# ScalarE's split of three weight strips moved behind its other work of the step, and a constant table fetched in four pieces

## The chip, the cores and the metric

One NeuronCore of a Trainium2 chip runs the whole program. The metric is the time of one execution on the device, in microseconds (us); the time of a kernel is the median of its runs. "The profiled execution" is one more run of the same program, taken with the hardware profiler.

Engines are named as in the profile: PE is TensorE (PEld its weight loads), DVE is VectorE, ACT is ScalarE, POOL is GpSimd, SP is the engine that issues most DMAs.

## What is computed

Two transformer blocks run one behind the other on 256 tokens of width 1024 (plus 16 meta tokens in the first), in float32. Only a part of the second block matters here. Cut to that:

```python
h = x                                     # second block, 256 tokens
proj = rmsnorm(h, norm_mix_w) @ w_in      # a, b, rq, rk, rv, rg
u = a * sigmoid(b)
y = causal depthwise conv of u, 31 taps, 512 channels, + conv_b
y_conv = silu(layernorm(y) * ln_w + ln_b)
# retention, 8 heads, chunks of 64: rotary on rq and rk
scores = (q k^T) * decay[head]            # decay: the constant table of the change
y_ret = silu(rg) * groupnorm(scores v + cross-chunk part) * gn_w
h = h + concat(y_conv, y_ret) @ w_out     # "wo2" in the kernel
k, v = split(rmsnorm(mem, norm_mem_w) @ xkv_w)   # 256 memory rows; k is "memk" in the kernel
h = h + cross_attention(rmsnorm(h) @ xq_w, k, v) @ xo_w
h = h + mlp(rmsnorm(h));  out = rmsnorm(h)
```

## The kernel before, in words

**Strips.** All weights lie in DRAM as strips. A strip is 128 output columns of a weight matrix, as 8 tiles (11 for two phases) of 128 rows each: one DMA of 512 KB on SP's queue into `raw`, a ring of four slots (`RING = 4`). To come near float32 accuracy with PE's faster fp32r format, each strip is split in two: ACT writes the rounded high half `whi` (`split_hi`, line 374), DVE the rest `wlo = raw - whi` (`split_lo`, line 385). PE then does three matmuls for each tile (lines 407 to 409 in `strip`; lines 1719 to 1721 in `pe_phases`). ACT and DVE split a strip three steps ahead of its use (`LEAD = 3`). SP may load a slot again as soon as DVE's half of its last strip is done.

**Phases.** The phases follow each other as one list of strips (`PHASES`), and every engine has its own program over them, ordered by hand and held together by semaphores. Each engine works strictly in its own order: what stands behind a waiting instruction waits too.

**The stretch around the change.** `pe_mixb`, `act_mixb` and `dve_mixb` go through 28 steps `q`. Steps 0 to 19 multiply the projection strips ("mixb"). Steps 20 to 27 are the memory key steps: they multiply the 8 strips of "memk". Those strips are *plain*: PE multiplies them as float32, straight out of `raw` (line 1362), and nobody splits them. So a slot that holds one is free only when PE has finished the step, and it is then that SP asks for the strip of four steps later.

In each step `act_mixb` first calls `split_hi` for the strip of step `q + 3`. In steps 17 to 24 that strip is plain and the call writes no instruction. In steps 25, 26 and 27 it is the first, second and third strip of wo2. Behind it come the other works of the step, if it has any: parts of the retention (`act_retention`: line 1555 writes the high half of one of four tiles of the retention's result, `z_hi`), and the copy of PE's result out of PSUM (`act_mixb_copy`, line 1515, `km<-bank` in the memory key steps).

DVE has in the same steps the taps of the depthwise convolution (`conv_taps`, line 1569, 124 in all, seven a step from step 20 on), parts of the retention (`dve_retention`: line 1683 makes the tile that line 1555 rounds, line 1693 takes its low half and waits for `z_hi`), and from step 22 on its half of the split behind the taps. The convolution is followed by a layer norm, cut in steps counted from step 27 (`LN0 = 27`):

- in step 26, behind the last taps: DVE sums the four tiles of the convolution (lines 1613, 1615);
- in step 27: PE sums them over the channels (line 1400). PE's wait there stands behind its last memk strip and ahead of all of wo2;
- in the first step of wo2: DVE subtracts the mean (line 1619), ACT squares (line 1521), behind its split of the fourth wo2 strip;
- behind the second strip of wo2: PE sums the squares (line 422); DVE has summed them by tile (lines 1624, 1626);
- halfway through the third strip: PE spreads the inverse root over the tokens (line 429); ACT and DVE finish the norm, and DVE's line 1637 writes the low halves that PE needs from the fifth strip on.

**The table.** `decay` is a constant of 128 x 8 x 384 float32 values, 1.5 MB, one slice of 384 for each head. POOL fetches it with one DMA on its own queue once PE is through with step 5 (`pe_done >= sc + 6`). It is read by DVE in four places, two heads at a time (line 1671, index `u` = 0 to 3), in steps 14, 16, 18 and 20; the first of them waits for `decay_in`.

**Rotary.** In steps 9 to 12 PE multiplies one of four tiles of the rotary part with a swap matrix (line 1379). From the third tile on it waits for DVE's work on the tile two before (`rot_step`, lines 1592 to 1595), and each time for ACT's copy of the tile (line 1515, `qr<-bank`), which stands in ACT's order behind a split.

Of the kernel before, what the change touches and what calls it, by code (L numbers as in the profile page):

```python
# [43 lines left out]
HEADS = 8  # L44
# [11 lines left out]
LEAD = 3  # L56
# [45 lines left out]
def build(nc, io):  # L102
# [12 lines left out]
    with ctx:  # L115
        def sem(name):
            return ctx.enter_context(nc.semaphore(name))
# [4 lines left out]
        def place(name, shape, dt=F32, at=None):  # L122

            size = int(np.prod(shape[1:])) * 4
            size = (size + 31) // 32 * 32
            where = top[0] if at is None else at[0]
            t = nc.alloc_sbuf_tensor_at(name, shape, dt, offset=where)
            if at is None:
                top[0] += size
            else:  # L130
                at[0] += size
                assert at[0] <= nc.sbuf_usable_end, (name, at[0])
            return t
# [101 lines left out]
        decay = place("decay", [P, HEADS, 384], F32, at)  # L235
# [28 lines left out]
        pe_done = sem("pe_done")  # L264
# [33 lines left out]
        decay_in, mem_in, glu_zero = sem("decay_in"), sem("mem_in"), sem("glu_zero")  # L298
# [36 lines left out]
        def gain(n, m):  # L335
            return gains[:, n * KT + m:n * KT + m + 1] if isinstance(m, int) else gains[:, bass.ds(m + n * KT, 1)]
# [25 lines left out]
        def split_hi(act, c0, per, i, j):  # L362


            static = isinstance(i, int)
            c = c0 + per * i + j
            if static and (c >= C or c in plain):
                return
            s = (c if static else c0 + j) % RING
            tiles = sizes[c] if static else sizes[c0 + per + j]  # L370
            act.wait_ge(w_in[s], (c // RING + 1) * 16 if static else (per // RING * i + ((c0 + j) // RING + 1)) * 16)
            if not (static and c < RING):
                act.wait_ge(pe_done, c - (RING - 1))
            nc.scalar.activation(whi[:, s, 0:tiles * P], raw[:, s, 0:tiles * P], ACT.Copy).then_inc(w_hi, 1)  # L374
# [154 lines left out]
        def act_norm(act, n, full):  # L529

            act_root(act, n, full)
            if n != N_FINAL:
                act_rstd(act, n, full)
# [798 lines left out]
        sc, sgrp = first["mixb"]  # L1332
# [123 lines left out]

        def act_mixb(act):
            for q in range(STEPS):
                split_hi(act, sc, 1, q, LEAD)
                if q == 0:  # L1460
                    act_norm(act, N_MIXB, False)
                if q == 1:

                    act.wait_ge(angle_step, ANGLE_STEPS)
                    nc.scalar.activation(sinv[:, :], angle[:, :], ACT.Sin).then_inc(cs_act, 1)
                    nc.scalar.activation(cosv[:, :], angle[:, :], ACT.Sin, scale=0.5).then_inc(cs_act, 1)
                if q in (ROWS0, ROWS0 + 1):
                    b = q - ROWS0
                    act.wait_ge(rows_in, 16)
                    nc.scalar.activation(vmem[:, b, :], vmem[:, b, :], ACT.Square,  # L1470
                                         accum_out=msum[:, b:b + 1]).then_inc(m_sq, 1)
                if MEM0 <= q < MEM0 + KT:
                    e = q - MEM0
                    if e == 0:
                        act.wait_ge(mem_in, 16)
                    nc.scalar.activation(mem[:, e, :], mem[:, e, :], ACT.Copy, scale=gain(N_MEM, e)).then_inc(m_scaled, 1)
                if q < 8 and q % 2 == 0:
                    act.wait_ge(acc_free, sgrp + q + 1)
                    nc.scalar.activation(sg[:, 0:NX], tg[:, 0:NX], ACT.Sigmoid).then_inc(cb_sig, 1)
                if q == 13:  # L1480
                    act.wait_ge(m_sq, 2)
                    nc.scalar.activation(col_root[:, 0, 0:2], msum[:, :], ACT.Sqrt, bias=epsc[:, 0:1],
                                         scale=1.0 / D).then_inc(m_sd, 1)
                if RV + 2 <= q < RV + 6:
                    t = q - 2 - RV
                    act.wait_ge(rv_tr, t + 1)
                    for b in range(2):
                        nc.scalar.activation(v2[:, b, t * P:(t + 1) * P], ps[3][:, NX + b * P:NX + (b + 1) * P],
                                             ACT.Copy, scale=inv[:, b:b + 1]).then_inc(rv_copied, 1)
                if q == 15:  # L1490
                    act.wait_ge(m_bc, 1)
                    nc.scalar.activation(memr[:, :], ps[7][:, 0:NX], ACT.Copy).then_inc(m_r, 1)
                if 17 <= q < 21:
                    act.wait_ge(acc_free, sgrp + q)
                    src = tg if q % 2 else tu
                    nc.scalar.activation(rg[:, q - 17, :], src[:, 0:NX], ACT.Silu).then_inc(rg_done, 1)
                if q >= RET0:
                    act_retention(act, q - RET0)
                act_layer_norm(act, q - LN0)
                if 8 <= q < RV:  # L1500
                    act_mixb_copy(act, q, qr[:, q - 8, :])
                if RV <= q < RV + 4:
                    if q == RV + 1:
                        act.wait_ge(glu_done, 4)
                    if q >= RV + 2:
                        act.wait_ge(rv_tr, q - RV - 1)
                    act_mixb_copy(act, q, (tu if q % 2 else tg)[:, 0:NX])
                if q >= 20:
                    act_mixb_copy(act, q, km[:, q - 20, :])

        def act_mixb_copy(act, q, dst):

            act.wait_ge(pe_done, sc + q + 1)
            act.wait_ge(acc_free, sgrp + q)
            nc.scalar.activation(dst, ps[banks[sgrp + q]][:, 0:NX], ACT.Copy).then_inc(acc_free, 1)
# [55 lines left out]
        def dve_mixb(dve):  # L1571
            for q in range(STEPS):
# [26 lines left out]
                if q >= RET0:  # L1599
                    dve_retention(dve, q - RET0)  # L1600
# [61 lines left out]
        def dve_retention(dve, r):  # L1662
            if r % 2 == 1 and r // 2 < HEADS // 2:
                u = r // 2
                if u == 0:
                    dve.wait_ge(decay_in, 16)
                else:
                    dve.wait_ge(ry_mm, u)
                dve.wait_ge(ra_mm, u + 1)
                for half in range(2):  # L1670
                    nc.vector.tensor_tensor(amat[:, half, :], ps[4 + half][:, 0:384], decay[:, 2 * u + half, :],
                                            ALU.mult).then_inc(ra_dec, 1)
            if r >= 6 and r % 2 == 0 and (r - 6) // 2 < 4:
                t = (r - 6) // 2
                dve.wait_ge(ry_copied, t + 1)
                dve.wait_ge(gn_bc, t + 1)
                nc.vector.scalar_tensor_tensor(csq[:, t, :], csq[:, t, :], vecs[:, V_GNW + t:V_GNW + t + 1],
                                               ps[7][:, NX:512], ALU.mult, ALU.mult).then_inc(gn_n, 1)
                dve.wait_ge(gn_n, t + 1)
                dve.wait_ge(rg_done, t + 1)  # L1680
                if t >= 2:
                    dve.wait_ge(z_lo, t - 1)
                nc.vector.tensor_tensor(zt[:, t % 2, :], csq[:, t, :], rg[:, t, :], ALU.mult).then_inc(gn_z, 1)
            if r >= 4 and r % 2 == 0 and (r - 4) // 2 < 4:
                t = (r - 4) // 2
                dve.wait_ge(gn_sd, t + 1)
                if t:
                    dve.wait_ge(gn_bc, t)
                nc.vector.reciprocal(col_inv[:, 1, :], col_root[:, 1, :]).then_inc(gn_r, 1)
            if r >= 7 and r % 2 == 1 and (r - 7) // 2 < 4:  # L1690
                t = (r - 7) // 2
                dve.wait_ge(z_hi, t + 1)
                nc.vector.tensor_tensor(oz2[:, t, 1, :], zt[:, t % 2, :], oz2[:, t, 0, :], ALU.subtract).then_inc(z_lo, 1)
# [402 lines left out]
        def _(pool):  # L2096
# [85 lines left out]
            pool.dma_start(vmem[:, :, :], io["mem_rows"]).then_inc(rows_in, 16)  # L2182
            pool.wait_ge(pe_done, sc + 3)
            pool.dma_start(mem[:, :, :], io["mem"]).then_inc(mem_in, 16)
            pool.wait_ge(pe_done, sc + 6)
            pool.dma_start(decay[:, :, :], io["decay"]).then_inc(decay_in, 16)

        @block.scalar
        def _(act):
# [31 lines left out]
            act_ff_in(act, "f2in", N_F2, NX)  # L2221
            act_residual(act, "f2out", N_MIXB, False, 2)
            act_mixb(act)
            act_wo2(act)
            act_xattn(act)
# [202 lines left out]
```

## Time and profile before

| | us |
|---|---|
| median of 3 runs | 988.0 |
| lowest and highest run | 987.85 and 991.9 |
| the profiled execution, its own time | 990.79 |
| the profiled execution, span from the first to the last instruction | 989.0 |

The profile gives for each engine the time in which it was busy, what it waited for, and the instructions in order of time. PE was busy for 974.1 us of the span (98%), DVE for 689.0 (70%), ACT for 514.0 (52%), POOL for 47.1 (5%). Times in the rows are counted from the span's start. The granted clock is a share of PE's full 2.4 GHz: 0.50 is 1.2 GHz.

### The profile page before, as it was taken

The page shows a single profiled execution, that of the slowest core. Times are in us where ns is not written, and L with a number is a line of the kernel's source. Part 1 is how long each engine was busy: PE and PEld are TensorE (multiplying, and loading weights), DVE is VectorE, ACT ScalarE, POOL GpSimd, SP SyncE. Part 2 cuts the span into 40 slices and gives each one's busy share as a digit, 9 for nine tenths or more (in the row PEclk, how much of TensorE's full clock was granted, in tenths as well). Part 3 has the DMA queues.
Part 4 walks back from the last instruction along what each step waited for, and adds up shares of the span by engine and source line. Part 5 has one row for each costly group of instructions (what it writes and reads, how often), then busy time and mean ns, then how long its engine had stood idle before and what let it go on. Part 6 is the DMA issues. An engine that isn't in the chain of part 4 may idle for free.

```text
span 989.0 us, 19893 instructions
## 1 busy us (share of the span) xinstructions
PE 974.1 (98%) x7355; PEld 923.3 (93%) x7355; DVE 689.0 (70%) x1231; ACT 514.0 (52%) x829; POOL 47.1 (5%) x74
## 2 busy tenths in 40 slices
PE   8999999999999999999999999998999999999997
PEld 8999999999988898999998899987998999998886
DVE  5766665546688778867666559998785398885553
ACT  6544454455465665655454456642765365554441
POOL 4600000011220000000000000000000000000000
PEclk9999999999999999999999999999999999999998
DMA  7555565436753344555566557414545345555551
GB/s 264 192 172 182 175 229 177 155 126 174 203 160 121 106 170 172 195 188 190 183 211 213 180 171 276 150 65 159 182 150 170 129 149 200 184 190 192 177 191 58
DMA packets 46540, 171.39 MB, mean 173 GB/s; under 512 B 5770, under 2 KB 6690, under 8 KB 46032
## 3 DMA queue, kind: packets, MB, share of 16 engines
q1 hardware_dynamic: 44352, 163.20, 48.8%
q0 software_dynamic: 1984, 7.34, 2.7%
q8 instruction: 40, 0.66, 0.3%
q14 instruction: 20, 0.16, 0.1%
q10 hardware_dynamic: 144, 0.03, 0.0%
HBM read 169.47 MB, written 1.75 MB: 173 GB/s over the span
## 4 chain that ended last, share of the span: by engine, by line
PE 91%; DVE 4%; DMA 2%; ACT 2%; issue 1%; SPq 0%; DVEq 0%; ACTq 0%
PE bank L407 20%; PE bank L408 20%; PE bank L409 20%; PE bank L411 11%; PE bank L412 6%; PE bank L1362 2%; PE bank L1719 1%; PE bank L1721 1%; PE bank L1720 1%; DMA raw<-in_w_mixb 1%; DVE wlo L385 1%; PE bank L1811 1%; PE bank L1812 1%; PE bank L1813 1%; PE bank L1911 1%
## 5 line engine op out<-in xcount | busy, mean ns | idle before, releaser
L407 PE MATMUL bank<-x,whi 128*128 128x256 f32 (+1 forms) x1464 | 418.6, 286 | 2.5 <-DVE x L515 2.5
L408 PE MATMUL bank<-x,whi 128*128 128x256 f32 (+1 forms) x1464 | 415.0, 283 | 0.0
L409 PE MATMUL bank<-x,wlo 128*128 128x256 f32 (+1 forms) x1464 | 413.4, 282 | 0.0
L385 DVE TENSOR_TENSOR wlo<-raw,whi 128x1024 fp32r<-128x1024 f32 (+1 forms) x285 | 359.6, 1265 | 38.2 <-ACT whi L374 38.1
L374 ACT ACTIVATE whi<-raw 128x1024 fp32r<-128x1024 f32 (+1 forms) x285 | 309.2, 1087 | 108.7 <-PE bank L409 42.6
L407 PEld LDWEIGHTS bank<-x,whi 128*128 128x128 f32 x1464 | 275.2, 188 | 11.1 <-issue 4.1
L409 PEld LDWEIGHTS bank<-x,wlo 128*128 128x128 f32 x1464 | 275.8, 188 | 0.0
L408 PEld LDWEIGHTS bank<-x,whi 128*128 128x128 f32 x1464 | 275.0, 188 | 0.3
L411 PE MATMUL bank<-hid,whi 128*128 128x512 f32 x400 | 141.4, 396 | 0.0
L412 PE MATMUL bank<-hid,wlo 128*128 128x256 f32 x400 | 112.8, 282 | 0.0
L411 PEld LDWEIGHTS bank<-hid,whi 128*128 128x128 f32 x400 | 75.2, 188 | 18.2
L412 PEld LDWEIGHTS bank<-hid,wlo 128*128 128x128 f32 x400 | 75.1, 188 | 0.0
L495 ACT ACTIVATE x<-res,gains 128x256 fp32r<-128x256 f32 (+2 forms) x48 | 24.2, 511 | 75.7 <-DVE res L788 38.9
L662 ACT ACTIVATE hid<-hd 128x272 f32 (+3 forms) x44 | 18.7, 424 | 86.2 <-DVE hd L697 86.2
L407 PE MATMUL bank<-hid,whi 128*128 128x272 f32 (+1 forms) x208 | 59.6, 287 | 0.0
L409 PE MATMUL bank<-hid,wlo 128*128 128x272 f32 (+1 forms) x208 | 59.5, 286 | 0.0
L408 PE MATMUL bank<-hid,whi 128*128 128x272 f32 (+1 forms) x208 | 59.4, 286 | 0.0
L1569 DVE SCALAR_TENSOR_TENSOR cy<-glu,convw,cy 128x256 f32<-128x256 f32 x120 | 49.3, 476 | 0.0
L785 DVE SCALAR_TENSOR_TENSOR res<-bank,res 128x256 f32<-128x256 f32 (+1 forms) x23 | 9.7, 422 | 50.2 <-PE bank L412 50.2
L694 DVE TENSOR_TENSOR tu<-bank,rstd 128x272 f32<-128x272 f32 (+1 forms) x44 | 19.0, 431 | 36.6 <-PE bank L409 36.6
L690 DVE TENSOR_TENSOR tg<-bank,rstd 128x272 f32<-128x272 f32 (+1 forms) x44 | 19.0, 432 | 30.1 <-PE bank L409 28.9
L408 PEld LDWEIGHTS bank<-hid,whi 128*128 128x128 f32 x208 | 39.3, 189 | 0.0
(291 smaller groups left out, 1221.6 us busy)
## 6 DMA issues: line engine op xcount, KB each, us to landing
raw<-in_w_f2in SPq DMA_DIRECT2D x44, 512.0 KB, 3.4
raw<-in_w_f1in SPq DMA_DIRECT2D x42, 512.0 KB, 3.4
raw<-in_w_mix SPq DMA_DIRECT2D x35, 512.0 KB, 3.8
raw<-in_w_up SPq DMA_DIRECT2D x32, 512.0 KB, 4.3
raw<-in_w_down SPq DMA_DIRECT2D x32, 512.0 KB, 4.4
raw<-in_w_f1out SPq DMA_DIRECT2D x16, 704.0 KB, 4.0
raw<-in_w_f2out SPq DMA_DIRECT2D x16, 704.0 KB, 4.2
raw<-in_w_mixb SPq DMA_DIRECT2D x20, 512.0 KB, 3.5
```

The costliest lines, as they stand in the source:

```text
L374: nc.scalar.activation(whi[:, s, 0:tiles * P], raw[:, s, 0:tiles * P], ACT.Copy).then_inc(w_hi, 1)
L385: nc.vector.tensor_tensor(wlo[:, s, 0:tiles * P], raw[:, s, 0:tiles * P], whi[:, s, 0:tiles * P], ALU.subtract).then_inc(w_lo, 1)
L407: nc.tensor.matmul(out, whi[:, s, w], hi, start=first, stop=False)
L408: nc.tensor.matmul(out, whi[:, s, w], lo, start=False, stop=False)
L409: mm = nc.tensor.matmul(out, wlo[:, s, w], hi, start=False, stop=last)
L411: nc.tensor.matmul(out, whi[:, s, w], both, start=first, stop=False)
L412: mm = nc.tensor.matmul(out[:, 0:NX], wlo[:, s, w], hi, start=False, stop=last)
L495: nc.scalar.activation(x_tile(0, m, full), res_tile(m, full), ACT.Copy, scale=gain(n, m)).then_inc(x_hi, 1)
L690: nc.vector.tensor_tensor(tg[:, 0:width], out, rstd[:, 0:width], ALU.mult).then_inc(acc_free, 1)
L694: nc.vector.tensor_tensor(tu[:, 0:width], out, rstd[:, 0:width], ALU.mult).then_inc(acc_free, 1)
L1362: mm = nc.tensor.matmul(out[:, 0:NX], raw[:, s, t * P:(t + 1) * P], mem[:, t, :], start=t == 0, stop=t == KT - 1)
L1569: nc.vector.scalar_tensor_tensor(cy[:, t, :], src, w, cy[:, t, :], ALU.mult, ALU.add).then_inc(conv_step, 1)
```

## The change

Two edits. In `act_mixb` the call of `split_hi` stands first in a step only up to step 19; from step 20 on it stands last, behind the retention's works and the copy of the step. And the table `decay` is fetched by four DMAs of two heads each (384 KB), the first where the single one was, each later one two steps further on and not before the piece ahead of it has landed; each of DVE's four readers waits for its own piece.

```diff
         def act_mixb(act):
             for q in range(STEPS):
-                split_hi(act, sc, 1, q, LEAD)
+                if q < 20:
+                    split_hi(act, sc, 1, q, LEAD)
...
                 if q >= 20:
                     act_mixb_copy(act, q, km[:, q - 20, :])
+                    split_hi(act, sc, 1, q, LEAD)
...
                 u = r // 2
-                if u == 0:
-                    dve.wait_ge(decay_in, 16)
-                else:
+                dve.wait_ge(decay_in, 16 * u + 16)
+                if u:
                     dve.wait_ge(ry_mm, u)
                 dve.wait_ge(ra_mm, u + 1)
...
-            pool.wait_ge(pe_done, sc + 6)
-            pool.dma_start(decay[:, :, :], io["decay"]).then_inc(decay_in, 16)
+            for u in range(HEADS // 2):
+                pool.wait_ge(pe_done, sc + 6 + 2 * u)
+                if u:
+                    pool.wait_ge(decay_in, 16 * u)
+                pool.dma_start(decay[:, 2 * u:2 * u + 2, :], io["decay"][:, 2 * u:2 * u + 2, :]).then_inc(decay_in, 16)
```

ACT, steps 24 to 27 and the first step of wo2, before. `whi<-raw` is a split (its `w_in3` to `w_in2` are the landings of strips 1 to 4 of wo2), `oz_108<-zt` the high half of a retention tile, `km<-bank` the copy of a memory key tile, `csq<-cy` the squares of the layer norm:

```order
L1555 ACTIVATE oz_108<-zt 128x256 [waits gn_z]
L1515 ACTIVATE km<-bank 128x256 [waits acc_free,pe_done]
L374 ACTIVATE whi<-raw 128x1024 [waits pe_done,w_in3]
L1515 ACTIVATE km<-bank 128x256 [waits acc_free,pe_done]
L374 ACTIVATE whi<-raw 128x1024 [waits pe_done,w_in0]
L1555 ACTIVATE oz_108<-zt 128x256 [waits gn_z]
L1515 ACTIVATE km<-bank 128x256 [waits acc_free,pe_done]
L374 ACTIVATE whi<-raw 128x1024 [waits pe_done,w_in1]
L1515 ACTIVATE km<-bank 128x256 [waits acc_free,pe_done]
L374 ACTIVATE whi<-raw 128x1024 [waits pe_done,w_in2]
L1521 ACTIVATE csq<-cy 128x512 [waits ln_cen] x2
```

The same place with the change (its first `km<-bank` row stands for two, those of steps 24 and 25):

```order
L1557 ACTIVATE oz_108<-zt 128x256 [waits gn_z]
L1517 ACTIVATE km<-bank 128x256 [waits acc_free,pe_done] x2
L374 ACTIVATE whi<-raw 128x1024 [waits pe_done,w_in3]
L1557 ACTIVATE oz_108<-zt 128x256 [waits gn_z]
L1517 ACTIVATE km<-bank 128x256 [waits acc_free,pe_done]
L374 ACTIVATE whi<-raw 128x1024 [waits pe_done,w_in0]
L1517 ACTIVATE km<-bank 128x256 [waits acc_free,pe_done]
L374 ACTIVATE whi<-raw 128x1024 [waits pe_done,w_in1]
L374 ACTIVATE whi<-raw 128x1024 [waits pe_done,w_in2]
L1523 ACTIVATE csq<-cy 128x512 [waits ln_cen] x2
```

The first wo2 split has moved behind one copy, the second behind the last retention tile and a copy, the third behind a copy; the fourth split and the squares stand where they stood.

POOL, the end of its program, before:

```order
L2181 MEMSET glu 128x4x30 [waits pe_done]
L2182 DMA vmem<-in_mem_rows 128x2048
L2184 DMA mem<-in_mem 128x2048 [waits pe_done]
L2186 DMA decay<-in_decay 128x3072 [waits pe_done]
L115 UNCONDITIONAL_BRANCH
```

And with the change:

```order
L2182 MEMSET glu 128x4x30 [waits pe_done]
L2183 DMA vmem<-in_mem_rows 128x2048
L2185 DMA mem<-in_mem 128x2048 [waits pe_done]
L2190 DMA decay<-in_decay 128x768 [waits pe_done]
L2190 DMA decay<-in_decay 128x768 [waits decay_in,pe_done] x3
```

The table's DMAs are the last instructions of POOL in both; nothing stands behind them.

## Rows read from the trace of the kernel before

**Rows 1.** The page: busy time of PE, and engines' shares of the chain ending last.

```profile
PE 974.1 (98%) x7355; PEld 923.3 (93%) x7355; DVE 689.0 (70%) x1231; ACT 514.0 (52%) x829; POOL 47.1 (5%) x74
...
PE 91%; DVE 4%; DMA 2%; ACT 2%; issue 1%; SPq 0%; DVEq 0%; ACTq 0%
```

**Rows 2.** PE's waits, whole span: releaser, us in total, times, longest.

```profile
PE bank L1400 <- DVE csq L1615: 2.7, 1, 2.7
PE bank L407 <- DVE x L515: 2.5, 5, 1.1
```

**Rows 3.** Timeline of PE: start us, us, what, count [idle before <-releaser].

```profile
689.37 0.70 PE L1400 MATMUL bank<-csq,ones 128*128 128x256 f32 x2 [2.73 <-DVE csq L1615]
...
697.09 0.50 PE L422 MATMUL bank<-ones,csq 128*128 128x1 f32 x4
...
703.42 0.28 PE L1719 MATMUL bank<-oz,whi 128*128 128x256 f32 x1
```

**Rows 4.** PE by stretches: length, busy (count), granted clock, DMA share, GB/s.

```profile
4.00:8.00 4.00, 2.86 (x21) 1.00 0.96 306
...
611.00:614.00 3.00, 2.25 (x18) 1.00 0.74 266
...
690.20:693.60 3.40, 3.40 (x18) 0.50 0.65 214
```

**Rows 5.** Timeline of ACT, steps 25 to 27 and first wo2 step.

```profile
679.00 1.06 ACT L374 ACTIVATE whi<-raw 128x1024 fp32r<-128x1024 f32 x1 [3.08 <-DMA raw<-in_w_wo]
679.97 0.37 ACT L1515 ACTIVATE km<-bank 128x256 f32<-128x256 f32 x1
683.55 1.06 ACT L374 ACTIVATE whi<-raw 128x1024 fp32r<-128x1024 f32 x1 [3.21 <-DMA raw<-in_w_wo]
684.51 0.40 ACT L1555 ACTIVATE oz<-zt 128x256 fp32r<-128x256 f32 x1
...
690.20 1.06 ACT L374 ACTIVATE whi<-raw 128x1024 fp32r<-128x1024 f32 x1 [2.29 <-DMA raw<-in_w_wo]
692.23 1.23 ACT L1521 ACTIVATE csq<-cy 128x512 f32<-128x512 f32 x2 [0.97 <-DVE cy L1619]
```

**Rows 6.** Timeline of DVE, step 25 to the third wo2 step.

```profile
676.72 0.42 DVE L1683 TENSOR_TENSOR zt<-csq,rg 128x256 f32<-128x256 f32 x1
...
680.09 1.23 DVE L385 TENSOR_TENSOR wlo<-raw,whi 128x1024 fp32r<-128x1024 f32 x1 [0.18 <-ACT whi L374]
684.94 0.42 DVE L1693 TENSOR_TENSOR oz<-zt,oz 128x256 fp32r<-128x256 f32 x1 [3.62 <-ACT oz L1555]
...
693.84 0.68 DVE L1624 TENSOR_TENSOR csq<-csq 128x512 f32<-128x512 f32 x1
694.56 0.43 DVE L1626 TENSOR_TENSOR csq<-csq 128x256 f32<-128x256 f32 x1
...
702.35 1.43 DVE L1637 TENSOR_TENSOR oz<-cy,oz 128x256 fp32r<-128x256 f32 x4 [0.91 <-ACT oz L1535]
```

**Rows 7.** Chain of waits, step 26: start us, us, what (a DMA from its issue).

```profile
679.77 3.75 DMA raw<-in_w_wo
```

**Rows 8.** The table's DMA and two strips' DMAs beside it (three views).

```profile
DMA to landing us min/median/max: 10.2/10.2/10.2
...
602.37 9.53 DMA raw<-in_w_mixb
...
L2076 SPq DMA_DIRECT2D raw<-in_w_mixb x1: 333/333/333, 608.9 to 608.9; - x1
```

**Rows 9.** Timeline of ACT, step 8.

```profile
611.92 1.06 ACT L374 ACTIVATE whi<-raw 128x1024 fp32r<-128x1024 f32 x1 [2.97 <-DMA raw<-in_w_mixb]
```

**Rows 10.** Timeline of PE, first and third rotary matmul.

```profile
613.31 0.70 PE L1379 MATMUL bank<-qr,swap 128*128 128x256 f32 x2 [0.76 <-ACT qr L1515]
...
620.11 0.67 PE L1379 MATMUL bank<-qr,swap 128*128 128x256 f32 x2
```

**Rows 11.** Timeline of DVE, rotary work that the third rotary matmul waits for.

```profile
619.55 0.41 DVE L1593 TENSOR_TENSOR hd<-bank,sinv 128x256 f32<-128x256 f32 x1
```

## The prediction

> **What bounds the kernel now.** First the page's busy times and the chain that ended last [rows 1]: PE is busy for 98% of the span and makes 91% of the chain. So an edit on ACT, DVE or a DMA queue counts only where PE waits for it. The second view is therefore PE's waits over the whole span [rows 2]: the largest is one wait of 2.7 us at line 1400, the first sum of the layer norm, for DVE. It stands at the end of the memory key steps, where the change is made.
>
> Third, the timelines around it. PE has finished its last memory key strip at 689.37 - 2.73 = 686.64 and resumes at 689.37 [rows 3]. DVE is late because it sat idle for 3.62 us before line 1693 at 684.94, until ACT had written the high half of the last retention tile [rows 6]. ACT wrote it at 684.51, though its input had been there since 676.72 + 0.42 = 677.14 [rows 5, 6]. In between ACT stood at the split of wo2's second strip, which had not landed: 3.21 us of waiting, up to 683.55 [rows 5]. A split that is due three strips later was queued ahead of work that is due now.
>
> Fourth, the clock. Right behind PE's wait the granted clock is 0.50 (1.2 GHz) from 690.20 to 693.60, for 18 matmuls [rows 4]. PE's wait thus costs twice: 2.73 us of standing, and about half of 3.40 us, 1.70 us, at the lower level. Other gaps left the clock at 1.00: in 4 to 8 us PE is busy 2.86 of 4 us, with one gap of 1.1 us [rows 2, 4], and in 611 to 614 us there is one of 0.76 us [rows 4, 10].
>
> **The split behind the other work.** Three splits move, with no instruction added; SP's loads stay where they are, since SP waits for PE and DVE and not for ACT. I follow them with whole durations from the rows; neighbours overlap by some 0.1 us, so the sums err to the late side.
>
> Step 25. SP issued the second wo2 strip at 679.77 [rows 7], on PE's end of that step, so the copy can start at 679.80. It takes 0.37, the split behind it 1.06 [rows 5]: it ends at 681.23 instead of 680.06. DVE's half takes 1.23 [rows 6] and ends at 682.46.
>
> Step 26. ACT's rounding of the retention tile now comes first, right behind that split: 681.23 + 0.40 [rows 5] = 681.63. DVE is free at 682.46 and does not wait. Line 1693 starts at 682.46 instead of 684.94: **2.48 us earlier**. Everything from there to PE's line 1400 is DVE's own work in a row (low half, seven taps, two sums), so PE resumes at 689.37 - 2.48 = 686.89. Some 0.25 us of its wait are left, or less.
>
> The clock: a gap of 0.25 us is far below the 0.76 and 1.1 us that left it alone, so I take back the whole **1.70 us**.
>
> Where the wait goes. PE now runs into the next part of the same layer norm, line 422 behind the second wo2 strip, which it reached at 697.09 without a wait [rows 3]. From line 1400 to there it took 7.72 us, less 1.70 at full clock 6.02, so it arrives at 686.89 + 6.02 = 692.91. But the squares stand behind ACT's split of wo2's fourth strip, which starts at 690.20 when that strip lands, 2.29 us of waiting [rows 5], and its load is tied to PE's last memory key strip, which does not move. The split ends at 691.26, the squares (1.23 [rows 5]) at 692.49, DVE's two sums (693.84 to 694.99, 1.15 [rows 6]) at 693.64, PE goes on at 693.69. A **new wait of 0.78 us**. DVE is no later than that: its third split and the mean's subtraction come before.
>
> The other two moved splits cost nothing. The second starts where it did, at its landing (683.55 [rows 5]). The third ends some 0.4 us later, behind a copy; its strip is multiplied only at 693.7. Behind line 422 the chain of the norm and PE's strips move alike: DVE's low halves for the fifth strip start at 702.35 [rows 6], PE's fifth strip at 703.42 [rows 3], and the chain loses no work in between. From there PE carries the lead to the end.
>
> Sum: 2.48 + 1.70 - 0.78 = **3.40 us** gained, which is the same as 697.09 - 693.69. Bounds: the new wait lies between 0 (a strip that lands early) and the 0.78, the clock's part between 0 and 1.70, the first wait's between 2.48 and 2.73.
>
> A rule to weigh against the clock's part. The row shows 18 slow matmuls and I count all of them. The Trainium skill, TensorE: Matmul & The Clock Gate (Part 1), says that the number of slow matmuls varies from run to run of the same kernel, and gives 6, 11 and 14 as counts at a kernel's start. With 6 here the part would be a third, about 0.57 us, and the sum 2.27 us (985.7 us); the one trace here can't show such a variation, and I stay with the row.
>
> **The table in four pieces.** The single DMA of 1.5 MB took 10.2 us, and a weight strip issued beside it at 602.37 took 9.53 us to land [rows 8]. ACT stood 2.97 us for that strip [rows 9], its copy behind the split came late, and PE waited 0.76 us for the copy before the first rotary matmul [rows 10]. With a first piece of a quarter the size the strip should land before ACT asks, at 608.95, and this wait goes. Yet I count it as **0**: the third rotary matmul, at 620.11 [rows 10], waits for DVE's line 1593, which ends at 619.55 + 0.41 = 619.96 [rows 11], and DVE is never idle between the two places, whatever ACT does. PE would come 0.76 us earlier and stand there instead. Bounds: 0 and 0.76. The waits of DVE for its pieces cost nothing: the last is issued some 20 us after the first and read in step 20, more than 30 us later still. Nothing stands behind these DMAs on POOL's queue.
>
> **The numbers.** The durations come from the profiled execution, whose own time is 990.79 us, 1.8 above its span and 2.8 above the median of the runs; with the change it should take 987.4. Against the median: 988.0 - 3.4 = **984.6 us**. About 0.5%, 4.9 us, is what a measurement of this kernel can tell from no change, so the likeliest outcome counts as the same.
>
> **The rivals.**
>
> *More is gained (0.14).* The new wait does not arise, because the fourth strip lands early, or the table's 0.76 us reach the end, because DVE's rotary work comes earlier too. Against it: the loads are tied to PE in both traces, and DVE's work has no gap to close. For it: nothing in the rows excludes a faster landing. The time: 988.0 - 3.40 - 0.78 = 983.8, with both 983.1, and with the whole 2.73 us of the first wait 982.8.
>
> *The clock falls all the same (0.14).* The new gap of 0.78 us, or what is left of the first, brings the clock to 0.50 for another 3.40 us. Against it stand the gaps of 0.76 and 1.1 us at a granted clock of 1.00; for it, that both came after other work than this. Then 1.70 us are lost: 986.3.
>
> *The edit doesn't do what it says (0.05).* DVE's wait is put down to ACT's line 1555, but another semaphore ends it, and it stays. Against it: DVE starts at 684.94, right behind the end of that instruction. Then nothing changes, 988.0.
>
> *Slower (0.05).* The pieces crowd the weight strips. Instead of one long transfer there are four, spread over steps 6 to 12, and each falls on a strip. Take the strip issued at 608.86 [rows 8]: it must be split, and the copy behind the split done, by PE's third rotary matmul at 620.11. Back from there, 0.4 for the copy and 1.06 for the split, it must land by about 618.6. So the mechanism decides only from a flight of 9.8 us on, and each us above that is a us of PE; it has to reach 9.8 + 3.4 = 13.2 us to eat the gain. The longest flight here, beside the whole table, is 9.53 us. At half as long again, 14.3 us, the kernel would take 988.0 - 3.4 + 4.5 = 989.1; twice over, 993.6. The Trainium skill, DMA: Bandwidth & Descriptors (Bandwidth), speaks against the edit here: batch DMAs to 1 MiB or more, and the pieces of 384 KB fall below that.
>
> The forecast itself has 0.62.
>
> **Range and chances.** 982.8 (the rival with all of the gains) to 987.2 (the clock's loss and some of a run's scatter; the three runs of before span 4 us). Faster by over 0.5%, below 983.1, needs the first rival in full or a lucky median: 0.12. Slower by over 0.5%: 0.03. Within 0.5%: 0.85.
>
> **What would show it.** Right: ACT's copy ahead of the split in step 25; DVE at line 1693 with no wait for ACT, at about 682.5; PE's wait at line 1400 below 0.3 us; a granted clock of 1.00 through the first wo2 strip; a new wait of about 0.8 us at line 422 for DVE; the wait before the first rotary matmul gone and one as long before the third. Wrong: a granted clock of 0.50 anywhere between 686 and 700 us; ACT waiting for a projection strip in steps 8 to 13; a PE wait at line 1400 of a microsecond or more; or a wait at the fifth wo2 strip.

## The result and the profile after

| | before | after |
|---|---|---|
| median, us | 990.88 (20 runs, 987.85 to 993.55) | 987.79 (20 runs, 986.01 to 989.15) |
| the profiled execution, us | 990.79 | 987.84 |
| its span, us | 989.0 | 986.0 |

The ratio is 0.9969, with a 95% interval of 0.9961 to 0.9977: 3.1 us faster (2.3 to 3.9), within the 0.5% that the prediction called the same. The gain was forecast as 3.4 us. The time was forecast as 984.6 us and came out at 987.8, outside the range, since the kernel before takes 990.9 us (median of 20 runs) and not the 988.0 of its first three runs.

PE's waits in the changed kernel, longest in total first (releaser, us in total, times, longest):

```profile
PE bank L407 <- DVE x L515: 1.8, 4, 1.2
...
PE bank L1379 <- DVE hd L1595: 1.0, 1, 1.0
PE bank L422 <- DVE csq L1628: 0.7, 1, 0.7
```

The wait at line 1400 [rows 2] is gone from the whole list, of which three lines are shown. Two of the changed kernel's waits are new, both for DVE: 1.0 us at line 1379 and 0.7 us at line 422. The timeline of ACT and then that of DVE show how the first went; all times in this trace lie 1.3 us late against those of before, for a reason told below:

```profile
681.10 0.38 ACT L1517 ACTIVATE km<-bank 128x256 f32<-128x256 f32 x1 [3.85 <-PE bank L1362]
681.38 1.05 ACT L374 ACTIVATE whi<-raw 128x1024 fp32r<-128x1024 f32 x1
682.32 0.41 ACT L1557 ACTIVATE oz<-zt 128x256 fp32r<-128x256 f32 x1
684.55 0.38 ACT L1517 ACTIVATE km<-bank 128x256 f32<-128x256 f32 x1 [1.82 <-PE bank L1362]
...
691.64 1.06 ACT L374 ACTIVATE whi<-raw 128x1024 fp32r<-128x1024 f32 x1 [2.30 <-DMA raw<-in_w_wo]
```

```profile
682.46 1.22 DVE L385 TENSOR_TENSOR wlo<-raw,whi 128x1024 fp32r<-128x1024 f32 x1 [1.22 <-ACT whi L374]
683.60 0.42 DVE L1694 TENSOR_TENSOR oz<-zt,oz 128x256 fp32r<-128x256 f32 x1
...
692.73 1.23 DVE L385 TENSOR_TENSOR wlo<-raw,whi 128x1024 fp32r<-128x1024 f32 x1 [0.94 <-ACT whi L374]
693.87 0.69 DVE L1626 TENSOR_TENSOR csq<-csq 128x512 f32<-128x512 f32 x1
694.59 0.42 DVE L1628 TENSOR_TENSOR csq<-csq 128x256 f32<-128x256 f32 x1
```

The copy, the split, then the retention tile, with no stop between them. DVE's low half (line 1694 now) follows its split without the 3.62 us of [rows 6]. What is left is the wait for wo2's fourth strip (2.30 us on ACT), as in [rows 5]. PE in the same stretch, and a window with its length, PE's busy time (count), the granted clock, the DMA share and GB/s:

```profile
688.02 0.70 PE L1400 MATMUL bank<-csq,ones 128*128 128x256 f32 x2
695.07 0.61 PE L422 MATMUL bank<-ones,csq 128*128 128x1 f32 x4 [0.69 <-DVE csq L1628]
```

```profile
688.00:695.00 7.00, 6.35 (x50) 1.00 0.82 293
```

There is no wait at line 1400 and a new one of 0.69 us at line 422, and the clock does not fall: it is 1.00 from 6 to 980 us. At the rotary matmuls (first and third), the other part of the change:

```profile
613.73 0.60 PE L1379 MATMUL bank<-qr,swap 128*128 128x256 f32 x2
...
621.44 0.67 PE L1379 MATMUL bank<-qr,swap 128*128 128x256 f32 x2 [1.04 <-DVE hd L1595]
```

The wait of [rows 10] has moved from the first to the third. The pieces land in 3.6 to 6.0 us instead of 10.2. Of the prediction's signs of being wrong one appeared: ACT waited 1.18 us for a projection strip at 615.49. PE's second rotary matmul, behind it, came without a wait, so it cost nothing here.

### The profile page after: what moved, and what is told of

Read it like the earlier page. It is cut to its first block, busy times and chain, and to the rows that moved or that the text cites. A ratio compares the mean times of both kernels' runs of the same rounds, so it can differ in the third digit from the quotient of the medians.

```text
span 986.0 us, 19899 instructions
## 1 busy us (share of the span) xinstructions
PE 973.5 (99%) x7355; PEld 923.5 (94%) x7355; DVE 688.7 (70%) x1231; ACT 513.7 (52%) x829; POOL 48.7 (5%) x77
## 4 chain that ended last, share of the span: by engine, by line
PE 90%; DVE 5%; ACT 2%; issue 1%; DMA 1%; SPq 0%; DVEq 0%; ACTq 0%
PE bank L407 20%; PE bank L408 20%; PE bank L409 19%; PE bank L411 11%; PE bank L412 6%; PE bank L1362 3%; DVE wlo L385 2%; PE bank L1720 1%; PE bank L1722 1%; PE bank L1721 1%; DVE cy L1571 1%; PE bank L1812 1%; PE bank L1813 1%; PE bank L1814 1%; ACT whi L374 1%
## 5 line engine op out<-in xcount | busy, mean ns | idle before, releaser
L407 PEld LDWEIGHTS bank<-x,whi 128*128 128x128 f32 x1464 | 276.1, 189 | 10.3 <-issue 5.2
```

The source lines that it names most:

```text
L407: nc.tensor.matmul(out, whi[:, s, w], hi, start=first, stop=False)
```

## The experiments

Each was run beside the kernel before on one chip; the ratio is to its runs there. The medians of before in the three groups were 991.07, 991.02 and 990.61 us. The runs of one program span 2 to 8 us, so effects below about 1 us are read from the traces instead. For that, four times between PE instructions that every program has, taken from the timelines: **A** from the 150th PE instruction ahead of the first rotary matmul to the third rotary matmul, **B** from the first memory key matmul to line 1400, **C** from line 1400 to line 422, **Sum** from A's start to the last matmuls of the phase xo (the output projection of the cross-attention). "Table" is the time in which the first or only piece landed. Each trace is one execution. All times are us.

| | ratio (95%) | A | B | C | Sum | table |
|---|---|---|---|---|---|---|
| before | 1 | 25.4 | 35.70 | 7.72 | 203.9 | 10.2 |
| before, again | 0.9996 (0.9986 to 1.0005) | 25.4 | 35.67 | 7.75 | 203.8 | 10.3 |
| the change | 0.9969 (0.9961 to 0.9977) | 25.4 | 33.03 | 7.04 | 200.6 | 6.0 |
| split only | 0.9971 (0.9958 to 0.9983) | 26.2 | 33.03 | 7.14 | 201.3 | 11.2 |
| table only | 0.9992 (0.9980 to 1.0004) | 25.4 | 35.62 | 6.19 | 202.3 | 5.9 |
| fillers | 0.9992 (0.9979 to 1.0004) | 25.6 | 35.71 | 6.19 | 202.3 | 10.6 |
| step 26 only | 0.9966 (0.9953 to 0.9979) | 28.9 | 32.81 | 7.43 | 204.1 | 12.3 |
| norm first | 0.9955 (0.9941 to 0.9968) | 25.4 | 33.04 | 6.19 | 199.7 | 6.0 |
| taps, pieces | 0.9960 (0.9946 to 0.9974) | 24.2 | 33.03 | 7.10 | 199.5 | 4.9 |
| taps, one table | 0.9970 (0.9956 to 0.9984) | 25.1 | 33.03 | 7.16 | 200.2 | 10.1 |
| both further steps | 0.9951 (0.9932 to 0.9969) | 24.2 | 33.04 | 6.19 | 198.6 | 5.6 |
| both, one table | 0.9954 (0.9936 to 0.9971) | 27.0 | 33.03 | 6.19 | 200.9 | 12.0 |
| two pieces | 0.9970 (0.9956 to 0.9983) | 25.4 | 33.04 | 7.15 | 200.8 | 8.2 |

**Before, again.** No edit.

> The kernel before once more, against itself. It shows how far two medians of the same program differ, and whether its profile falls again into the wait of about 2.7 us at line 1400 with a granted clock of 0.50 behind it. Theory (the change's gain of 3.1 us is real, and the 988.0 us of three runs was a low draw): ratio 1.000 within 0.15%, median near 990.9 us, both features in the profile. Rival (the difference of the medians is mostly scatter between runs of one program): a ratio off 1.000 by 0.2% or more.

990.74 us (12 runs) beside 991.07 (35 runs). Ratio and both features as expected: a gap of 2.69 us at line 1400 and a granted clock of 0.50 for 3.41 us behind it. The 988.0 us were a low draw.

**The split alone.** The first and second hunk of the change's diff.

> The split behind the other work alone; the table is fetched whole as before. Theory (all of the gain is the split's): 3.1 to 3.4 us faster than before, ratio near 0.9967; the wait of 0.8 us before the first rotary matmul stays, that before the third does not appear. Rival (the table has part of it): 2.4 to 2.7 us faster, ratio near 0.9975.

The interval of the ratio holds both forecasts. B and C are nearly as short as in the change (0.1 us apart), so this gain is the split's. But the wait before the first rotary matmul was 1.8 us here and not 0.8, and A is 0.8 us longer than in before: a first sign that this wait varies.

**The table alone.** The other two hunks.

> The table in four pieces alone; the split stands first as before. Theory (DVE takes the saved wait back at the third rotary matmul): the same as before, ratio 1.000 within 0.0008; a PE wait of 0.8 to 1.0 us at line 1379 for DVE instead of one for ACT; the wait at line 1400 and the granted clock of 0.50 behind it as before. Rival (the 0.76 us reach the end): ratio 0.9992 or below, 0.76 us faster.

Two things came out. A is the same to 0.02 us as in the traces of before, with the wait moved to the third rotary matmul (1.04 us for DVE), as the theory has it. And the clock did not fall, though PE waited as before; the row and the two windows, to its end and behind it:

```profile
690.28 0.70 PE L1400 MATMUL bank<-csq,ones 128*128 128x256 f32 x2 [2.65 <-DVE csq L1615]
```

```profile
687.60:690.28 2.68, 0.03 (x1) 1.00 0.59 150
690.28:697.00 6.72, 6.72 (x55) 1.00 0.83 268
```

So the fall behind such a wait is not certain. The time, 0.8 us below before with an interval from 2.0 faster to 0.4 slower, does not decide between the theory and its rival, and a missing fall would shorten it too. For a table that lands as in the trace of before, A decides for the theory.

**Fillers in the wait.** This tests the clock alone. A filler is a matmul whose result nobody reads; the first added line keeps the fillers from their bank (`ps[7]`) until DVE's group norm has read it.

```diff
+                pe.wait_ge(gn_n, 4)
+                for _ in range(12):
+                    filler()
                 pe.wait_ge(ln_sum, 2)
```

> The kernel before with 12 idle matmuls of 128 columns on ones (about 2.6 us of PE work, result unused) in PE's wait at line 1400; DVE is as late as before, only the clock can change. Theory (about half of the gain is the clock's): granted clock 1.00 right behind line 1400 and 1.7 us faster than before, ratio near 0.9983. Rival (the clock's fall is not caused by the wait, or its loss is made up for elsewhere): ratio 1.000.

PE filled the wait (the 12 fillers appear as 24 matmul records), reached line 1400 as late as before, and the clock stayed:

```profile
685.97 2.84 PE L597 MATMUL bank<-ones 128*128 128x128 f32 x24
688.87 0.70 PE L1403 MATMUL bank<-csq,ones 128*128 128x256 f32 x2
```

```profile
689.00:697.00 8.00, 8.00 (x67) 1.00 0.82 278
```

C is 6.19 us instead of 7.72: a fall costs 1.53 us, not 1.70. Over the runs the gain is 0.8 us and unclear by its interval. How often the clock falls can only be estimated. The mean granted clock is 0.9958 over 35 runs of before, 0.9972 over the 12 with fillers and 0.9979 over 20 of the change, and one fall, 3.41 us at 0.50, is 0.0017 of it. That gives, as an estimate, 0.8 to 1.2 falls a run, or 1.3 to 1.9 us at 1.53 us each. The estimate is rough, since the mean also holds a stretch at 0.50 behind PE's last matmul, where PE is idle and loses nothing: 5.2 us in before, from 983.8 us on, and 3.0 to 5.5 us over the traces, which is 0.0015 to 0.0028 of the mean. The times don't settle it either. Among the 35 runs of before the median is 993.1 us at 0.994 (4 runs), 991.5 at 0.995 (10), 990.4 at 0.996 (10), 990.6 at 0.997 (10) and 988.3 at 0.998 (1): longest at the low end, but level between 0.996 and 0.997.

**Only the split of step 26 moved.**

```diff
-                split_hi(act, sc, 1, q, LEAD)
+                if q != 26:
+                    split_hi(act, sc, 1, q, LEAD)
...
                     act_mixb_copy(act, q, km[:, q - 20, :])
+                if q == 26:
+                    split_hi(act, sc, 1, q, LEAD)
```

> Of the three splits only that of step 26 stands last; those of steps 25 and 27 stand first as before, and the table is fetched whole. Theory (only the split ahead of the last retention tile held DVE, and the next limit is the landing of wo2's fourth strip): no PE wait at line 1400, a wait of about 0.9 us at line 422, and the stretch from line 1400's predecessor to line 422 as short as in the changed kernel; time as with all three moved, 2.6 to 3.3 us below before, ratio 0.9967 to 0.9974. Rival (the order in steps 25 and 27 matters too): a wait of 0.5 us or more is left at line 1400, or the gain differs from that of the split alone by 1 us.

B and the ratio say that one moved split is enough. PE reaches line 1400 0.22 us earlier than in the change and waits 1.19 instead of 0.69 us at line 422, as it would if the limit there is the fourth strip; B and C together come within 0.2 us of the change's. The profiled execution was the slowest of its seven runs, 994.1 us against a median of 987.5. Its trace shows what the whole table can do, at the first rotary matmul:

```profile
618.57 1.15 PE L1379 MATMUL bank<-qr,swap 128*128 128x256 f32 x2 [2.88 <-ACT qr L1518]
```

```profile
618.60:622.00 3.40, 3.40 (x14) 0.51 0.41 116
```

There is a wait of 2.88 us, a clock at half behind it, and an A 3.5 us above before. Sum is as long as in before, the split's gain in B spent again.

**The layer norm's work ahead of the splits in wo2**, on top of the change (its square root is taken out of the step, so that the split can stand between it and what follows; DVE's order changes alike):

```diff
+                if j == 0:
+                    act_layer_norm(act, 1)
+                if j == 2:
+                    act_ln_root(act)
                 split_hi(act, oc, 1, j, LEAD)
-                act_layer_norm(act, STEPS + j - LN0)
+                if j == 2:
+                    act_conv_out(act)
...
                 dve_layer_norm(dve, STEPS + j - LN0)
-                split_lo(dve, oc, 1, j, LEAD)
+                if j == 1:
+                    split_lo(dve, oc, 1, 0, LEAD)
+                    dve_layer_norm(dve, 3)
+                if j:
+                    split_lo(dve, oc, 1, j, LEAD)
```

> The changed kernel with the layer norm's work ahead of the splits in wo2: ACT's squares ahead of the split of the fourth strip, its square root ahead of the split of the sixth, DVE's sums and reciprocal ahead of its halves. Theory (the new wait at line 422 is the landing of the fourth strip, passed on by ACT's order): that wait of 0.7 us falls below 0.1 us, and the time by 0.7 us against the changed kernel, ratio to before near 0.9962. Rival (the wait only moves on, to line 429 or the fifth strip): a PE wait of 0.4 us or more at one of these, ratio 0.9969 as with the change.

PE reaches line 422 without a wait:

```profile
693.87 0.50 PE L422 MATMUL bank<-ones,csq 128*128 128x1 f32 x4
```

The wait is gone (C 6.19) and comes back nowhere: Sum is 0.9 us shorter. The new wait was the fourth strip's landing, passed on by ACT's order.

**Three taps moved off step 9**, with the table in pieces and whole:

```diff
-            steps = [4] * 6 + [3] * 4 + [5] * 3 + [8] * 3 + [7] * 7
+            steps = [4] * 5 + [1] + [3] * 4 + [6] * 3 + [8] * 3 + [7] * 7
```

> The changed kernel with three taps of the convolution moved on DVE from step 9 to steps 14 to 16, so DVE reaches the rotary work 1.2 us earlier. Theory (the table's pieces free PE of 0.9 us at the first rotary matmul, and DVE takes it back at the third): the wait at line 1379 falls from 1.0 us to below 0.2 us, and PE is 0.9 to 1.1 us faster from ahead of the first to the third rotary matmul; up to 0.3 us of it may come back at line 1400, where DVE has no slack. Time 0.7 to 1.1 us below the changed kernel, ratio to before near 0.9960. Rival (DVE is the limit of the whole stretch up to line 1400): the 1 us comes back in full as a wait between step 14 and line 1400, ratio 0.9969.

> The same three taps moved, the split behind the other work, but the table fetched whole. Theory (the pieces are worth something only where DVE is not the limit): PE waits 0.8 to 1.8 us at the first rotary matmul for ACT's copy as before, and from ahead of it to the third it takes 0.9 us or more longer than with the pieces; time 0.8 to 1.1 us above the kernel with taps moved and pieces, ratio to before near 0.9969. Rival (taps moved alone do it): the same time as with the pieces, within 0.3 us.

With pieces A falls by 1.2 us, and none of it comes back: B is unchanged. With the whole table, in a trace where it landed quickly (10.1 us), A is 0.9 us and Sum 0.7 us longer, and PE waits 0.7 us at the first rotary matmul. So in the traces the pieces are worth nothing while their wait is within the 1 us by which DVE is the limit, and the full wait once DVE is not. The times, 987.16 and 987.94 us, differ as forecast, but their intervals overlap.

**Both further steps**, and the same with one table.

> The changed kernel with both further steps: three taps moved off step 9, and the layer norm's work ahead of the splits in wo2. Theory (the two waits, 1.0 us before the third rotary matmul and 0.7 to 1.0 us at line 422, are independent and both go): neither is left above 0.2 us; PE's time from ahead of the first rotary matmul to the end of wo2's stretch 1.9 to 2.1 us below that of the changed kernel's profile; time 1.5 to 2.0 us below the changed kernel, ratio to before near 0.995. Rival (one turns into the other, DVE being full up to line 1400): only about 1 us below, ratio near 0.996.

> The same with the table fetched whole. Theory (a strip beside the whole table lands 9.5 to 11.7 us after its issue, from run to run, and with DVE relieved all of PE's wait for ACT's copy reaches the end): a PE wait of 0.7 to 2.9 us at the first rotary matmul, 0.8 to 2 us above the kernel with pieces, ratio near 0.9965, and more scatter. Rival (the pieces are worth nothing): the same within 0.3 us.

Neither wait is left in the first; Sum, the shortest here, is 2.0 us below the change's. At 986.33 us, ratio 0.9951, it also has the lowest median, 1.5 us below the change's, or 1.8 us by the ratios. But the intervals of the two ratios overlap, and with the layer norm's step alone the median is 986.41 us, so the runs do not show it to be the fastest. With one table the profile has a wait of 2.56 us at the first rotary matmul (table 12.0 us) and a Sum 2.4 us longer, but the medians are level, 986.41 and 986.33 us: in the times of the runs the rival is not beaten. That profile was among the slower of its seven runs (988.06 us). What the pieces bring on average stays open.

**Two pieces of 768 KB.**

> The changed kernel with the table in two pieces of 768 KB. The strip beside a piece lands late by about the piece's own bytes: 9.5 to 11.7 us beside 1.5 MB, 5.3 to 5.8 us beside 384 KB. Theory (size alone counts): about 7 us beside 768 KB, which is in time for ACT; no wait for the first rotary matmul, everything as with four pieces, ratio near 0.9969. Rival (it takes pieces as small as four): a strip of 9 us or more and a PE wait above 0.5 us at the first rotary matmul.

The first piece took 8.2 us and the strip beside it 7.6 (issued at 602.01, landed at 609.59). PE does not wait at the first rotary matmul; everything is as with four pieces. So far as one trace shows, the rival falls.

## Why the prediction was right or wrong

**The time was wrong, by the anchor.** The step that failed is "Against the median: 988.0 - 3.4 = 984.6": its first term was 988.0 and measures 990.88 over 20 runs, while its second, 3.4, measures 3.1 (2.3 to 3.9). The prediction had two anchors, the profiled execution (990.79 us) and the median of three runs (988.0, with one of them at 991.9), and took the lower. The medians of all further groups of runs put the kernel before at 990.6 to 991.1. From the profiled execution the same sum gave 987.4; the changed kernel's profiled execution took 987.84, its median is 987.79. So close a match of the profiled executions has some luck in it: two steps of 1.4 and 1.0 us, told at the end, nearly cancel between the two profiles. The range was drawn around the anchor as if it were exact, with "some of a run's scatter" of 1 us where three runs spanned 4.

**The first wait** (2.48 us) measured B's 2.67: durations added end to end erred to the late side, as said. The 0.25 us that the prediction left over at line 1400 were not there. DVE started line 1694 without a wait, and one moved split suffices for it.

**The clock** (1.70 us) costs 1.53 us where it falls. That it would be taken back whole held in the trace; that it falls each time did not: it fell behind waits of 2.73, 2.69 and 2.88 us and not behind 2.65 and 2.56. So the term holds for a run with a fall and is too large as an average if some runs have none; how many have none is open. The Trainium skill (TensorE: Matmul & The Clock Gate, Part 1) says that the number of slow matmuls at a kernel's start varies from run to run. The traces show the like behind a wait: 18 and 16 slow matmuls in the two of the kernel before, 14 in the fall at the rotary matmul, and none where the clock did not fall. Each fall lasted 3.41 us. The rival that the new gap would bring the clock down did not come in any of the six traces with a gap of 0.7 to 1.2 us at line 422.

**The new wait** (0.78 us) is 0.69 us in the row, 0.85 by C (7.04 - 6.19). In place and cause it came as forecast. The three terms as measured in the traces, 2.67 + 1.53 - 0.85 = 3.35, stand beside 3.40.

**The table** (0) was right for the traces compared and too narrow as a statement on the kernel. The wait before the first rotary matmul was 0.76 us in the one trace I had. Over the seven traces with the whole table it was 0.70, 0.76, 0.92, 1.13, 1.79, 2.56 and 2.88 us, growing with the table's landing from 10.1 to 12.3 us. DVE covers about 1 us of it; what goes beyond lengthens A. With pieces it was gone in all six traces, but the medians of the runs do not show what that is worth.

**Slower** did not come: the strips beside the four pieces took at most 5.8 us, far from the 9.8 from which the mechanism decides. The Trainium skill (DMA: Bandwidth & Descriptors, Bandwidth) asks for 1 MiB or more in a DMA to reach 75% of the peak rate. Here the pieces of 384 KB lost nothing that PE waited for; what PE waited for, 0.7 to 2.9 us in the traces, was a strip beside the one transfer of 1.5 MB.

## What to carry to other kernels

In a queue that works strictly in order, an instruction that may wait for a transfer belongs behind all work of its step that others wait for now; look for the engine whose input is ready and whose output is late, and at what stands between. A freed wait runs into the next link of the same chain, so follow that chain to its next fixed point (here the landing of the fourth strip). The gain is the time from there back to PE's old arrival at the same place; and that arrival was itself 1.53 us earlier in a run whose clock had not fallen. Forecast a difference; if an absolute time is wanted, three runs that span 4 us are no anchor for it.

## What had not been expected of the hardware

Two phases that the edits don't touch run at one of two paces, a whole phase long, with the clock granted in full. The first PE wait of the mixer's first phase stands at the same place in each program; in before, in the change and with fillers:

```profile
224.79 0.76 PE L902 MATMUL bank<-sq,sel 128*128 128x144 f32 x4 [0.40 <-ACT sq L1056]
```

```profile
226.15 0.76 PE L902 MATMUL bank<-sq,sel 128*128 128x144 f32 x4 [0.40 <-ACT sq L1056]
```

```profile
224.32 0.76 PE L902 MATMUL bank<-sq,sel 128*128 128x144 f32 x4 [0.40 <-ACT sq L1056]
```

Between the same two matmuls of the first feed-forward phase, some 1040 apart, all traces take either 129.6 to 129.8 or 131.0 to 131.3 us; in the last phase 89.0 or 90.0. In the comparison of before and after these two steps of 1.4 and 1.0 us went in opposite directions, and with the start of the program they hid the 3.3 us in a span difference of 3.0. What chooses the pace is open. Since each step is of 1 us or more, it probably has a part, with the clock's falls and the table's landing, in the scatter of the runs; no run separates these parts.
